# A projection kernel on 8 cores: opening stage with packed parameters, modulation weights loaded by halves, and another division of split and normalisation work between the engines

### What is the reference?

```python
shift, scale, gate = split(silu(c) @ w_ada + b_ada)      # w_ada: 1024 x 3072
h    = layernorm(x) * (1 + scale) + shift                # x: 2048 x 1024
proj = h @ w_in                                          # w_in: 1024 x 4104, the last 8 columns are forget logits
# 4 heads of differential attention, 8 heads of forgetting attention on parts of proj
y    = concat(ya * silu(gate_a), yb * silu(gate_b)) @ w_out
out  = layernorm(2 ** 0.25 * x + gate * y) * ln_g + ln_b
```

### What was edited?

The small parameters come as two packed arrays (`columns`, first of all transfers, and `early`, behind weight block 0) instead of nine small transfers among the large ones. w_ada arrives as contiguous 512 KB pieces, all of half 0 before block 0 and half 1 behind it. The high part is no longer a copy of the modulated tile: VectorE computes it from the PSUM bank with the same scale and shift (it still waits for ScalarE's modulated tile, and the bank is free only after it). Low parts of chunks 1 to 3 are all made on GpSimd; of chunk 0 VectorE makes k 0 to 3, 5 and 7. VectorE normalises two row tiles of chunk 0 and one of each later chunk, ScalarE the others; the normalisation of the chunk after next moves forward, from behind tile 7's split to behind tile 6's. The split of weight block 0 stands before the second half of the modulation, and projection "K" of chunk 0 runs tiles 0 to 3 between the steps of the second half. The last chunk of x has a region of its own. In the diff, `...` marks what is left out: declarations, renamed inputs and semaphores.

```diff
...
@@ -326,6 +326,8 @@
         def x_slot(ch, j):
+            if ch == NC - 1:
+                return late_lo[:, :, ch * CH + j * P:ch * CH + (j + 1) * P]
             if ch % 2 == 0:
                 at = SEQ - CH if ch else SEQ - 2 * CH
                 return early_hi[:, 2 * j:2 * j + 2, at:at + CH]
@@ -334,6 +336,21 @@
+        def x_half(ch, j, i):
+            n = KT // 2 if ch == NC - 1 else 1
+            return x_slot(ch, j)[:, i * n:(i + 1) * n, :]
+
+        def x_tile(ch, j, k):
+            if ch == NC - 1:
+                return x_slot(ch, j)[:, k, :]
+            return x_slot(ch, j)[:, k // 4, (k % 4) * P:(k % 4 + 1) * P]
+
+        def norm_on_dve(ch, j):
+            return j < (TPC // 2 if ch < 1 else 1)
+
+        def normalized(ch, on_dve):
+            return sum(norm_on_dve(u, j) == on_dve for u in range(ch + 1) for j in range(TPC))
+
         def shift_row(half):
             return k_t[0:1, half * CH:(half + 1) * CH]
@@ -378,7 +395,7 @@
         def lo_on_dve(t):
             ch, k = divmod(t, KT)
-            return k in (1, 3) if ch == 0 else k % 3 == 1
+            return ch == 0 and (k < KT // 2 or k % 2 == 1)
         def h_split(t):
@@ -440,7 +457,7 @@
             def load_x(ch):
                 for j in range(TPC):
                     t = ch * TPC + j
-                    sp.dma_start(x_slot(ch, j), x[t * P:(t + 1) * P, :].rearrange("p (a b) -> p a b", a=2)).then_inc(x_in[t], 16)
+                    sp.dma_start(x_slot(ch, j), x[t * P:(t + 1) * P, :].rearrange("p (a b) -> p a b", a=KT if ch == NC - 1 else 2)).then_inc(x_in[t], 16)
             def load_block(b):
                 if b >= 2:
@@ -448,23 +465,18 @@
                     sp.wait_ge(*w_split(b - 2))
                 sp.dma_start(w_raw[:, b % 2], w_blocks[b]).then_inc(raw_in[b % 2], 16)
-            sp.dma_start(c_col[:, :], c.rearrange("(k p) -> p k", p=P), allow_slow_non_contiguous=True).then_inc(c_in, 16)
+            sp.dma_start(columns_sb[:, :], columns).then_inc(columns_in, 16)
             load_x(0)
             sp.dma_start(consts_sb[:, :], consts).then_inc(consts_in, 16)
-            sp.dma_start(bf_raw[:, :, :], w_bf).then_inc(bf_in, 16)
-            sp.dma_start(ada_bias[:, :], b_ada[0:2 * DM].rearrange("(k p) -> p k", p=P), allow_slow_non_contiguous=True).then_inc(bias_in, 16)
-
-            small = [lambda: sp.dma_start(norm_col[:, :], norm_g.rearrange("(p a) -> p a", a=1), allow_slow_non_contiguous=True),
-                     lambda: sp.dma_start(forget_b[:, :], b_forget.partition_broadcast(P))]
-            for i, row in enumerate((lam_q1, lam_k1, lam_q2, lam_k2)):
-                small.append(lambda i=i, row=row: sp.dma_start(lam_rows[:, i, :], row.partition_broadcast(P)))
-            for n in range(2 * KT):
-                half, k = divmod(n, KT)
-                src = w_ada[k * P:(k + 1) * P, 0:2 * DM].rearrange("p (s h n) -> p s h n", s=2, h=2)
-                sp.dma_start(w_ada_sb[:, half, k], src[:, :, half, :]).then_inc(ada_in[n], 16)
-                if n < len(small):
-                    small[n]().then_inc(small_in, 16)
+
+            def load_ada(half):
+                for k in range(KT):
+                    sp.dma_start(w_ada_sb[:, half, k], w_ada[half, k]).then_inc(ada_in[half * KT + k], 16)
+
+            load_ada(0)
             load_block(0)
+            sp.dma_start(early_sb[:, :], early_cols).then_inc(early_in, 16)
+            load_ada(1)
             load_x(1)
             load_x(2)
@@ -475,7 +487,8 @@
                 sp.dma_start(rel_diag[at, i * A_HEADS:(i + 1) * A_HEADS], rel_bias).then_inc(sel_in, 16)
             load_block(1)
-            sp.wait_ge(xt_done, 2 * KT)
+            sp.wait_ge(ada_rows, 2)
+            sp.wait_ge(ada_acc, 2 * KT)
             load_x(3)
             for b in range(2, 4 * GROUPS):
                 load_block(b)
...
@@ -542,11 +555,12 @@
             pool.wait_ge(ones_ready, 1)
             pool.tensor_copy(ones_r[:, :], ones[:, :]).then_inc(ones_r_ready, 1)
-            pool.wait_ge(bf_in, 16)
+            pool.wait_ge(early_in, 16)
             pool.wait_ge(bf_step, 1)
-            pool.tensor_copy(bf_w[:, :, 0:B_HEADS], bf_raw[:, :, :]).then_inc(bf_step, 1)
+            pool.tensor_copy(bf_w[:, :, 0:B_HEADS], bf_raw).then_inc(bf_step, 1)
             pool.wait_ge(bf_step, 2)
-            pool.tensor_tensor(bf_w[:, :, LO_AT:BF_COLS], bf_raw[:, :, :], bf_w[:, :, 0:B_HEADS].bitcast(F32), ALU.subtract).then_inc(bf_ready, 1)
+            pool.tensor_tensor(bf_w[:, :, LO_AT:BF_COLS], bf_raw, bf_w[:, :, 0:B_HEADS].bitcast(F32), ALU.subtract).then_inc(bf_ready, 1)
+
             for t in range(NC * KT):
                 if not lo_on_dve(t):
                     split_h(t)
...
@@ -697,7 +711,9 @@
             def normalize(ch):
                 act.wait_ge(norm_ready, ch + 1)
-                for j in range(TPC // 2, TPC):
+                for j in range(TPC):
+                    if norm_on_dve(ch, j):
+                        continue
                     act.activation(x_slot(ch, j), x_slot(ch, j), ACT.Identity, scale=rstd[:, j:j + 1], bias=mean_rstd[:, j:j + 1]).then_inc(xn_ready_a, 1)
             inverse_deviation(0)
@@ -705,7 +721,7 @@
             for half in range(2):
                 act.wait_ge(ada_rows, half + 1)
                 act.activation(shift_row(half), misc[half][0:1, :], ACT.Copy).then_inc(ada_copied, 1)
-                if half:
+                if half == 0:
                     split_hi(0)
                 act.wait_ge(mod_ready, 2 * (half + 1))
                 for k in range(half * KT // 2, (half + 1) * KT // 2):
...
@@ -857,14 +873,16 @@
             def normalize(ch):
-                for j in range(TPC // 2):
+                for j in range(TPC):
+                    if not norm_on_dve(ch, j):
+                        continue
                     dve.tensor_scalar(x_slot(ch, j), x_slot(ch, j), mean_var[:, j, 0:1], rstd[:, j:j + 1], ALU.subtract, ALU.mult).then_inc(xn_ready_d, 1)
-                dve.wait_ge(xn_ready_d, TPC // 2 * (ch + 1))
+                dve.wait_ge(xn_ready_d, normalized(ch, True))
             def split_h_hi(t):
                 ch, k = divmod(t, KT)
                 dve.wait_ge(mod_done, t + 1)
-                dve.tensor_copy(h_hi[:, k, ch * CH:(ch + 1) * CH], modulated[t % 4]).then_inc(hi_done, 1)
+                dve.tensor_scalar(h_hi[:, k, ch * CH:(ch + 1) * CH], st[t % 3][:, :], scale1[:, k:k + 1], shift[:, k:k + 1], ALU.mult, ALU.add).then_inc(hi_done, 1)
             def split_h_lo(t):
                 ch, k = divmod(t, KT)
...
@@ -931,16 +947,15 @@
             normalize(0)
             for n in range(KT):
                 sum_scale(n)
-            sum_scale(KT)
             modulation(0)
+            split_w_lo(0)
             lambda_products()
-            for n in range(1, KT):
-                if n % 2 and n // 2 < KT // 2:
-                    split_h(n // 2)
-                sum_scale(KT + n)
+            for k in range(KT // 2):
+                split_h(k)
+                sum_scale(KT + 2 * k)
+                sum_scale(KT + 2 * k + 1)
             lambdas()
             modulation(1)
-            split_w_lo(0)
             for k in range(KT // 2, KT):
                 split_h(k)
                 half_stats(1, 2 * (k - KT // 2))
@@ -974,16 +989,16 @@
             for ch in range(1, NC - 1):
-                for n in range(TPC):
-                    half_stats(ch + 1, n)
                 for k in range(KT):
                     split_h(ch * KT + k)
                     if k < TPC:
-                        half_stats(ch + 1, TPC + k)
-                    if k == 4:
+                        half_stats(ch + 1, 2 * k)
+                        half_stats(ch + 1, 2 * k + 1)
+                    if k == TPC:
                         statistics(ch + 1)
-                deviation(ch + 1)
-                normalize(ch + 1)
+                    if k == KT - 2:
+                        deviation(ch + 1)
+                        normalize(ch + 1)
             take_z(0)
             for k in range(KT):
                 split_h(3 * KT + k)
...
@@ -1263,13 +1278,13 @@
         def _(pe):
             def transpose_x(t):
                 ch, k = divmod(t, KT)
-                pe.wait_ge(xn_ready_d, TPC // 2 * (ch + 1))
-                pe.wait_ge(xn_ready_a, TPC // 2 * (ch + 1))
+                pe.wait_ge(xn_ready_d, normalized(ch, True))
+                pe.wait_ge(xn_ready_a, normalized(ch, False))
                 if t >= 3:
-                    pe.wait_ge(mod_done, t - 2)
+                    pe.wait_ge(hi_done, t - 2)
                 for j in range(TPC):
-                    ins = pe.transpose(st[t % 3][:, j * P:(j + 1) * P], x_slot(ch, j)[:, k // 4, (k % 4) * P:(k % 4 + 1) * P], ident)
+                    ins = pe.transpose(st[t % 3][:, j * P:(j + 1) * P], x_tile(ch, j, k), ident)
                 ins.then_inc(xt_done, 1)
             pe.wait_ge(consts_in, 16)
@@ -1303,11 +1318,7 @@
```

(76 more changed lines are left out.)

### What does the profiler show before the change?

How to read it: one execution, slowest core, us unless ns; L and a number is a source line. 1 busy time by engine, 2 the same in 40 slices (tenths; PEclk the granted TensorE clock), 3 DMA queues, 4 the chain that set the end, 5 groups by cost and what they waited for, 6 DMA issues and landing times.

```text
span 732.6 us, 9994 instructions; the slowest of 8 cores (718.2 to 732.6 us)
## 1 busy us (share of the span) xinstructions
PE 672.9 (92%) x3592; PEld 560.5 (77%) x3592; DVE 430.1 (59%) x956; ACT 247.4 (34%) x538; POOL 210.4 (29%) x296
## 2 busy tenths in 40 slices
PE   0577799999999999999999999999999999999793
PEld 0025565889888888888888888888888888888672
DVE  4248975556455634663565366636473637389977
ACT  1013654323232323333332333333333333347301
POOL 1003333114131413132323222322223232314842
PEclk9988999999999999999999999999999999999897
DMA  6697210101010101010101010100010000137241
GB/s 154 176 318 258 102 43 30 58 1 59 0 59 1 58 1 57 1 59 5 54 0 58 14 46 1 58 27 31 15 45 30 30 30 30 30 98 275 59 144 57
DMA packets 22065, 47.11 MB, mean 64 GB/s; under 512 B 5760, under 2 KB 5888, under 8 KB 22016
## 3 DMA queue, kind: packets, MB, share of 16 engines
q1 hardware_dynamic: 22016, 46.47, 19.8%
HBM read 45.42 MB, written 1.05 MB: 63 GB/s over the span
## 4 chain that ended last, share of the span: by engine, by line
PE 83%; DVE 8%; SPq 4%; DMA 2%; issue 2%; ACT 1%; POOL 1%; DVEq 0%
PE proj L1346 18%; PE proj L1348 17%; PE proj L1347 17%; PE st L1419 10%; PE po L1457 9%; SPq L464 2%; PE misc L1442 2%; DMA w_ada_sb<-in_w_ada 2%; DVE h_hi L867 1%; PE st L1272 1%; PE po L1462 1%; DVE k_t L906 1%; PE misc L1427 1%; PE proj L1360 1%; PE proj L1361 1%
## 5 line engine op out<-in xcount | busy, mean ns | idle before, releaser
L1346 PE MATMUL proj<-h_hi,w_hi 128*128 128x512 f32 (+1 forms) x640 | 267.4, 418 | 8.0 <-POOL h_lo L541 6.2
L1348 PE MATMUL proj<-h_hi,w_lo 128*128 128x512 f32 (+1 forms) x640 | 237.4, 371 | 0.0
L1347 PE MATMUL proj<-h_lo,w_hi 128*128 128x512 f32 (+1 forms) x640 | 236.9, 370 | 0.0
L1346 PEld LDWEIGHTS proj<-h_hi,w_hi 128*128 128x128 f32 x640 | 121.1, 189 | 26.9 <-POOL h_lo L541 8.2
L1348 PEld LDWEIGHTS proj<-h_hi,w_lo 128*128 128x128 f32 x640 | 120.7, 189 | 21.3
L1347 PEld LDWEIGHTS proj<-h_lo,w_hi 128*128 128x128 f32 x640 | 121.4, 190 | 13.6
L565 POOL TENSOR_TENSOR sums<-scores 128x256 f32<-128x256 f32 x15 | 11.1, 739 | 368.6 <-ACT scores L688 368.6
L572 POOL TENSOR_TENSOR sums<-scores,sums 128x224 f32<-128x224 f32 (+6 forms) x210 | 105.6, 503 | 23.3
L1419 PE MATMUL st<-q_pad,k_t 128*128 128x64 f32 (+7 forms) x512 | 92.9, 304 | 0.8 <-ACT q_pad L649 0.6
L1419 PEld LDWEIGHTS st<-q_pad,k_t 128*128 128x128 f32 x512 | 82.6, 189 | 12.1 <-issue 0.7
L1085 DVE TENSOR_TENSOR scores<-scores,misc 128x512 f32<-128x512 f32 (+3 forms) x120 | 45.6, 448 | 62.5 <-PE misc L1436 62.5
(11 more groups left out here) (207 smaller groups left out, 759.8 us busy)
## 6 DMA issues: line engine op xcount, KB each, us to landing
w_raw<-in_w_blocks SPq DMA_DIRECT2D x32, 512.0 KB, 3.3
w_ada_sb<-in_w_ada SPq DMA_DIRECT2D x16, 512.0 KB, 13.8
early_hi<-in_x SPq DMA_DIRECT2D x8, 512.0 KB, 12.7
w_raw<-in_w_ada SPq DMA_DIRECT2D x8, 512.0 KB, 4.1
y_t<-in_x SPq DMA_DIRECT2D x4, 512.0 KB, 9.8
v<-in_x SPq DMA_DIRECT2D x4, 512.0 KB, 10.6
late_lo<-in_w_out SPq DMA_DIRECT2D x4, 512.0 KB, 7.4
late_hi<-in_w_out SPq DMA_DIRECT2D x4, 512.0 KB, 6.9
```

The lines of the kernel that those rows point to most:

```text
L1346: pe.matmul(out_ap, w_hi[:, b % 2, k, :], hi, start=(k == 0), stop=False)
L1347: pe.matmul(out_ap, w_hi[:, b % 2, k, :], lo, start=False, stop=False)
L1348: ins = pe.matmul(out_ap, w_lo[:, b % 2, k, :], hi, start=False, stop=(k == KT - 1))
```

### How fast was the old version?

| | |
|---|---|
| time before, median of 3 runs | 732.79 us (730.02 to 733.04) |
| profiled execution, its own time | 734.37 us |
| span of its slowest core (core 0) | 732.6 us |
| spans of cores 0 to 7 | 732.6, 718.2, 727.5, 731.5, 726.3, 722.8, 723.9, 726.4 us |
| TensorE busy, share of core 0's span | 672.9 us, 92% |
| VectorE, ScalarE, GpSimd busy | 430.1, 247.4, 210.4 us |
| second half of shift and scale begins (DVE L918), cores 0, 3 | 62.15, 54.1 us |
| DMA of core 0 in 0 to 40 us, 40 to 63 us | 178 GB/s at share 0.68, 334 GB/s at share 1.01 |
| TensorE busy on core 0 in 63 to 131 us | 60.3 of 68.0 us |
| TensorE busy on core 0 in 300 to 500 us | 199.85 of 200 us |

### What did the forecast say?

The prediction took core 0's wait for data to bound the opening, TensorE to be full from the projections on, and VectorE to bind chunk 1. Gains of 13 + 4 = 17 us gave 716 us, range 705 to 725.

### Did it help?

The edit cost 1.7% of the run time.

| | before | after |
|---|---|---|
| time, median | 732.91 us (4 runs) | 744.28 us (4 runs, 743.93 the lowest) |
| ratio to before, 95% interval | | 1.0167 [1.0129, 1.0205] |
| span of the slowest core / mean of the 8 cores | 732.6 / 726.2 us | 742.4 / 738.8 us |
| second half of shift and scale begins, mean of the cores | 54.1 us | 50.8 us |
| first score matmul (end of the stage), mean of the cores | 124.1 us | 135.3 us |

A few runs, of either kernel, have one die at a much lower clock and are left out of the ratio. The kernel became slower by 1.7%. Nearly all of the loss arises between the second half of shift and scale and the first scores: there the cores lose 14.5 us on the mean, after 3.3 us gained ahead of it. Behind the first scores they lose 1.4 us more (602.1 us before, 603.5 after).

What follows compares the result with a forecast made beforehand.

Steps and rivals of the forecast that it cites:

- The term for the chunks: Projection stage: 4 us gained in chunk 1, nothing in the later chunks.
- the term for the opening: Before the second half of shift and scale: 18 us gained on core 0, about 13 on the slowest core.
- That the undisturbed DMA rate would hold in the opening: Opening: with small transfers packed, about 290 GB/s from 3 us, a little under the undisturbed rate.
- That the second half would begin near 44 us because data bound it: Opening, core 0: last w_ada piece near 41 us, second half of shift and scale near 44 instead of 62.15 us.
- That the slowest core would gain 13 us by the opening: Opening: core 0 gains 18 us, core 3 about 10, the slowest core then about 13 of the 19 us.
- That what the opening gives is kept to the end: From the projections on: TensorE is full, so the opening's gain is kept to the end.
- That chunk 1 would gain 4 us since VectorE was its bound: Chunk 1 of the projections: VectorE busy 19.25 of 21 us loses low parts and one normalisation, 4 us gained.
- That the later chunks would stay as they were, GpSimd's longer low part being paid for by VectorE's relief: Chunks after chunk 1: VectorE loses low parts of 0.69 us, GpSimd takes 1.28 us each; nothing gained.
- That the high part from PSUM is longer than the copy: Projection stage, on VectorE: the PSUM-sourced high part is longer than the copy; no size given.
- The strongest way to the other side: Memory no faster for eight cores, half 1 as late, GpSimd 2 us more per chunk: about 737 us; slower 0.03.

Runs made afterwards that it cites:

- the opening alone: Changed kernel with statistics and normalisation placing, low parts and normalisation division of chunks 1 to 3, and the copied high part, as before: 726.01 us, ratio 0.9935.

### Why was the prediction wrong?

The forecast was 716 us, from 13 us gained in the opening on the slowest core, 4 us gained in chunk 1 and nothing in the later chunks. The kernel measured 744.28 us, a loss of 1.7% where 2.3% of gain had been forecast. Two steps failed. The term for the chunks had the wrong sign: the sum had no cost for the new order of work on VectorE at the end of chunks 1 and 2, and the parts of the change that concern the chunks and the high part cost 2.3% together. And the term for the opening was too large: with the high part as before it gained 4.8 us, not 13.

**The main cause of the loss is where the normalisation was put.** Moving deviation and normalisation of the next chunk from behind the split of tile 7 to ahead of it costs 6 to 9 us: with that one edit undone the changed kernel took 735.31 us instead of 744.28 (ratios to the kernel before 1.0039 [1.0025, 1.0053] and 1.0167 [1.0129, 1.0205]), and the edit alone in the kernel before took it from 733.22 to 739.37 us (1.0091 [1.0061, 1.0120]). In the trace of core 3 VectorE spends 2.8 us on the normalisation while tile 7 waits. TensorE then idles for 2.57 us at the end of chunk 1, and the granted clock of the following 6 us is 0.52, close to the 1.2 GHz level. So logits matmuls start 0.43 us apart instead of 0.23. With the normalisation behind tile 7 the longest wait at that place is 0.93 us and the clock stays at full speed.

The Trainium skill (TensorE: Matmul & The Clock Gate, section What's actually happening) says that "the default state is throttled, and activity releases the throttle"; the rows agree, as the clock falls behind a stretch in which TensorE was partly idle and is back at full before the last of the logits. The clock doesn't fall every time: in chunk 2 two of the eight cores had the same wait and kept the full clock. They took 19.3 us for the chunk, the two cores whose clock fell longest 22.1 us, and all took 18.4 us with the normalisation behind tile 7. So the wait costs 0.9 us there and the clock up to 2.8 us.

The work moved was also not late where it stood: in the kernel before, core 3 finishes it at 83.58 us, behind tile 7's matmuls and twelve of the logits matmuls, and transposes the next chunk's first tile at 83.94 us without a wait.

Point by point:

- **That the undisturbed DMA rate would hold in the opening**: right. Core 3 had 342 GB/s at 20 to 30 us, where it had 154 before, and on it the first half of shift and scale begins at 32.1 us instead of 41.1.
- **That the second half would begin near 44 us because data bound it**: wrong; it began at 50.2 us on core 3 and 50.8 us on the mean. The step set a bound by the arrival of bytes and forgot that a faster supply uncovers the next limit. Between 30 and 50 us of core 3 after, TensorE waited for a w_ada piece once:

```profile
DVE shift L934 <- PE po L1312: 5.4, 1, 5.4
...
PE misc L1297 <- DMA w_ada_sb<-in_w_ada: 1.2, 1, 1.2
```

  These are waits of that stretch (us in total, times, longest). The second half now takes 18.1 us from the first (32.1 to 50.2), before it took 13.0 (41.1 to 54.1): its steps share VectorE and TensorE with the splits and matmuls of tiles 0 to 3, as the chain that ended last shows on core 3 after:

```profile
44.14 1.60 DVE L924 SCALAR_TENSOR_TENSOR k_t<-w_ada_sb,silu_c,k_t 128x512 f32<-128x512 f32 x2
```

```profile
45.30 0.95 PE misc L1297 x2
46.25 0.43 PE proj L1357
47.14 0.95 PE misc L1297 x2
48.09 0.42 PE proj L1357
48.98 0.79 PE po L1308 x8
```

  (the first fence is the timeline, VectorE's last sums; the second the chain, start and length). VectorE's sums end by 45.7 us; then TensorE still has its own steps and the matmuls of two tiles ahead of the columns. The high part from PSUM delays the second half too: with it four kernels have it at 50.8 to 51.8 us on the mean of the cores, with the copy four others at 48.6 to 49.5 us.
- **That the slowest core would gain 13 us by the opening**: wrong. The opening with nothing else of the change gained 4.8 us (726.01 against 730.8 us). The 13 was also a little more than its own terms give: core 3, with 10 us and the 1.2 us of the block's split gained and 1.1 us ahead of core 0 at the end, gives 12.
- **That what the opening gives is kept to the end**: right. With the opening alone the first score comes 4.7 us earlier on the mean of the cores (119.4 against 124.1 us), and the kernel is 4.8 us faster.
- **That chunk 1 would gain 4 us since VectorE was its bound**: wrong in sign. VectorE's busy time did fall, and the chunk became longer: on core 3 from 22 us (66 to 88 us, VectorE busy 18.64) to 28 us (66 to 94 us, VectorE busy 16.15). The step took the busiest engine of a stretch for its limit. What counts is the order of work on that engine: which of its instructions stands ahead of the one that TensorE needs next.
- **That the later chunks would stay as they were, GpSimd's longer low part being paid for by VectorE's relief**: wrong. All low parts of chunks 1 to 3 on GpSimd, added alone to the opening, cost 4.3 us (0.9994 [0.9979, 1.0010] against 0.9935 [0.9914, 0.9955]), and TensorE's waits for them grew from 8.3 to 11.6 us. More than half of it lies in chunk 3, which took 17.6 us instead of 15.2, and 19.2 us on three cores, where the clock fell for the logits. The transposes of a tile stand behind the matmuls of the third tile before, so a low part of 1.27 us instead of 0.69 us lengthens that loop; that this is the way it costs time is argued and not tried by itself. The copy that makes the high part grew as well, from 0.78 to 1.01 us on the mean (core 3, 60 to 122 us), as more of it runs beside GpSimd.
- **That the high part from PSUM is longer than the copy**: right in kind. It takes 0.81 us where the copy takes 0.42 us when nothing holds it; added alone to the opening it made 1.9 us (0.9961 [0.9943, 0.9978]), with overlapping intervals. Put back to the copy in the changed kernel it gave 4.9 us (739.41 us). What the traces show of it lies mostly in the opening, where the second half came later with it; chunk 2 took 15.9 us with it and 16.0 us without.
- **The strongest way to the other side**, as the prediction saw it, was slower memory and 2 us per chunk for GpSimd's low parts, 737 us. Its first half didn't happen; its second half was near in size (4.3 us in three chunks), but the larger cost, the normalisation's place, was in neither the sum nor this rival, though the diff shows it.

The ledger in ratios to the kernel before: opening -0.65%; high part from PSUM +0.26%; low parts on GpSimd +0.59%; statistics in pairs nothing that can be measured (726.19 against 726.01 us); normalisation ahead of tile 7 +1.28% (in the kernel before, alone, +0.91%). That leaves 0.19% (1.0039 less 0.9935, 0.0026 and 0.0059), less than the width of one interval, for ScalarE's third row tile of each normalisation and for the parts acting together; neither was tried alone. The traces show the third row tile at work, here on core 3 after, at the start of chunk 1:

```profile
62.59 1.25 ACT L717 ACTIVATE y_t<-y_t,mean_rstd,rstd 128x1024 f32<-128x1024 f32 x1 [1.09 <-DVE mean_rstd L872]
63.74 2.36 ACT L717 ACTIVATE v<-v,mean_rstd,rstd 128x1024 f32<-128x1024 f32 x2
...
66.19 0.41 PE L1287 MATMUL st<-consts_sb,y_t 128*128 128x128 f32 x2 [1.75 <-issue]
```

TensorE idles 1.75 us and starts as the third row tile ends (66.10 us). In the kernel with the new opening and the high part from PSUM alone, which has two row tiles on ScalarE, it idled 0.43 us there. From the second half to this transpose the two kernels take 16.0 and 14.8 us on the mean of the cores, so the third row tile costs about 1.2 us at this place.

Not all of the 9 us belongs to the normalisation's place: the stage itself shows 5.4 us of them (84.5 to 79.1 us on the mean of the cores). The rest lies behind the first score matmul, in code that the edit doesn't touch. That part took 603.5 us on the mean of the cores in the changed kernel's trace, 602.1 us in the trace of the kernel before, and 600.9 to 601.7 us in the traces of all eight other kernels tried. In the changed kernel cores 0 to 3 had a granted clock of 0.98 from 200 to 300 us and the other four 1.00; with the low parts shared as before, and all else as changed, all eight had 1.00, and this kernel took 601.4 us there. So some 2 us of the 744.28 us are likely not of the change's making, and the comparisons with it contain them: 9.0, 4.9 and 3.4 us for the three parts put back one at a time. Why the clock was lower on these four cores the runs don't tell.

### What carries over to other kernels?

Before work is moved forward on an engine, ask which instruction it is put in front of, and who waits for that one. Work with slack belongs behind the last thing that TensorE needs, also when the engine looks nearly idle: on the cores whose clock fell longest, a gap of 2.6 us cost more in clock afterwards (2.8 us in chunk 2) than in waiting (0.9 us). When a transfer is made faster, forecast from the next limit, here the sums and matmuls in series, and not from the bytes.

### What did the runs show of the hardware?

- A tiny VectorE instruction of 128x4 elements took 1.27 us where its like takes 0.16 us, from 78.85 to 80.12 us, while GpSimd ran a low part from 78.83 to 80.11 us. The Trainium skill (SBUF — State Buffer, section Who interferes with whom) says that a VectorE instruction with two inputs in SBUF contends with a GpSimd instruction that reads SBUF; the trace agrees. By these durations it added about 1.1 us to the wait of tile 7.
- The copy that makes the high part is also longer beside a low part on GpSimd, the form from PSUM isn't. High parts in the kernel before and after, core 3 (66 to 122 and 66 to 131 us; count, duration in ns min/median/max):

```profile
L867 DVE CAST h_hi<-work x12: 412/667/1468, 71.3 to 113.4; 128x512 fp32r<-128x512 f32 x12
```

```profile
L885 DVE TENSOR_SCALAR h_hi<-st,scale,shift x24: 756/808/812, 67.7 to 125.5; 128x512 fp32r<-128x512 f32 x24
```

  These twelve copies range from 412 to 1468 ns, the other form from 756 to 812 ns. Of all 25 copies of core 3 in 60 to 122 us before, the ten that overlap no low part on GpSimd took 0.37 to 0.43 us and the fifteen that overlap one 0.53 to 1.47 us; their mean is 0.77 us. So in the chunks the two forms differ by far less than 0.81 less 0.42 us a tile, which fits the 15.9 and 16.0 us of chunk 2.
